# Fetching a stage's inputs in the stage before it, in a fused RWKV-7 and differential-attention layer

**Profile.** How to read it: one execution, slowest core, us unless ns; L and a number is a source line. 1 busy time by engine, 2 the same in 40 slices (tenths; PEclk the granted TensorE clock), 3 DMA queues, 4 the chain that set the end, 5 groups by cost and what they waited for, 6 DMA issues and landing times. The chain is left out here.

```text
span 3743.0 us, 56377 instructions
## 1 busy us (share of the span) xinstructions
PE 3479.2 (93%) x21081; PEld 2281.9 (61%) x21081; DVE 2335.3 (62%) x4283; ACT 1409.3 (38%) x2572; POOL 382.0 (10%) x679
## 2 busy tenths in 40 slices
PE   7999998799999997999999986899999959999998
PEld 5788886344444446777777773566777634444444
DVE  3555555799999944566665655777777734444443
ACT  3445444132332322222222204566666622323322
POOL 0343333000000002222222200000000000000000
PEclk9999999899999998999999998999999979999999
DMA  4353435522222224433333352300000041222121
GB/s 145 134 163 116 138 120 174 184 73 102 100 101 92 84 87 131 132 116 106 107 107 107 107 164 79 96 11 14 11 14 11 12 185 54 80 80 80 59 74 44
DMA packets 307944, 355.04 MB, mean 95 GB/s; under 512 B 122380, under 2 KB 234712, under 8 KB 305312
## 3 DMA queue, kind: packets, MB, share of 16 engines
q1 hardware_dynamic: 294304, 341.82, 27.8%
q10 hardware_dynamic: 13440, 10.49, 0.9%
HBM read 194.95 MB, written 157.29 MB: 94 GB/s over the span
## 5 line engine op out<-in xcount | busy, mean ns | idle before, releaser
L595 PE MATMUL cv_pj<-cv_uT,w 128*128 128x257 f32 (+1 forms) x2240 | 503.3, 382 | 0.0
L595 PEld LDWEIGHTS cv_pj<-cv_uT,w 128*128 128x128 f32 (+1 forms) x2240 | 410.4, 186 | 89.1 <-issue 21.8
L1592 PE MATMUL at_g<-at_kT,at_qz 64*128 64x512 f32 x1088 | 303.6, 634 | 30.8 <-DMA at_kT<-scratch_q_kT 25.5
L875 DVE TENSOR_TENSOR rs_tt<-rs_tt,rs_tmp 128x63 f32<-128x63 f32 (+31 forms) x315 | 288.9, 917 | 10.8
L873 DVE TENSOR_TENSOR rs_tmp<-rs_tt,rs_al 128x63 f32<-128x63 f32 (+31 forms) x315 | 284.2, 902 | 15.6 <-DMA rs_al<-scratch_ablk 6.0
L1615 PEld LDWEIGHTS at_pb<-at_v,at_attT 128*128 128x128 f32 x2176 | 249.8, 192 | 64.6 <-issue 47.0
L1544 DVE CUSTOM_DVE_ANT_0 at_sca<-at_g,at_nd 128x1024 f32<-128x1024 f32 (+1 forms) x144 | 167.8, 1166 | 183.5 <-PE at_g L1592 183.0
L1863 PE MATMUL fn_gb<-fn_wg,fn_hT 128*128 128x512 f32 x640 | 278.0, 592 | 1.7 <-ACT fn_hT L1722 1.7
L1863 PE MATMUL fn_hb<-fn_wo,fn_mixT 128*128 128x512 f32 x640 | 279.4, 594 | 0.3 <-ACT fn_mixT L1722 0.3
L1615 PE MATMUL at_pb<-at_v,at_attT 128*128 128x128 f32 x2176 | 265.1, 279 | 13.0 <-ACT at_attT L1502 13.0
L944 PE MATMUL rs_tm<-w,x_pair 128*128 128x512 f32 x480 | 214.1, 604 | 32.4 <-DMA rs_gains<-in_da_k_norm_dram 19.8
(11 more groups left out here) (256 smaller groups left out, 5773.7 us busy)
## 6 DMA issues: line engine op xcount, KB each, us to landing
un_pk<-scratch_packs SPq DMA_DIRECT2D x80, 640.0 KB, 3.9
scratch_packs<-cv_pk SPq DMA_DIRECT2D x19, 2048.0 KB, 6.7
w<-in_w_in_dram SPq DMA_DIRECT2D x6, 2048.0 KB, 12.0
x_pair<-in_x_dram SPq DMA_DIRECT2D x20, 512.0 KB, 3.6
scratch_uT<-cv_uT SPq DMA_DIRECT2D x5, 2048.0 KB, 7.9
scratch_ablk<-cv_ab SPq DMA_DIRECT2D x80, 128.0 KB, 3.6
rs_al<-scratch_ablk SPq DMA_DIRECT2D x5, 2048.0 KB, 8.9
scratch_gate<-rs_tok_out SPq DMA_DIRECT2D x40, 256.0 KB, 2.4
```

The costliest lines, as they stand in the source:

```text
L595: last = nc.tensor.matmul(pj[n % 3][0:r, 0:HALF], w[:, c, m * P:m * P + r], uT[b % 2][:, c, HALF * hf:HALF * hf + HALF], start=(c == 0), s ...
L875: last = nc.vector.tensor_tensor(target, target, part, ALU.add)
L1592: last = nc.tensor.matmul(gb[m][:, c * 512:(c + 1) * 512], qz[par][rows, h, :], kT[rows, h, at:at + 512], start=True, stop=True)
```

**Starting point.**

- time, median of three runs: 3749.05 us (3742.22 to 3749.46)
- the profiled execution, its own time: 3744.75 us
- its span in the trace: 3743.0 us
- PE busy: 3479.2 us (93%)
- DVE busy: 2335.3 us (62%)
- ACT busy: 1409.3 us (38%)
- DMA, mean rate: 95 GB/s

**Computes.**

```
def hybrid_layer(h, p_i, lam_init, prm):
    u = rmsnorm(h, prm['norm_pre'])
    proj = u @ prm['w_in']
...
    c = centred_conv(proj[..., :o0], prm['rw_conv_w'], prm['rw_conv_b'])
    y_rw = rwkv7_mixer(c, ...)
    y_rw = y_rw.astype(h.dtype) * jax.nn.silu(proj[..., o0:o1])
    y_da = diff_attention_mixer(proj[..., o1:o2], proj[..., o2:o3], proj[..., o3:o4], ...)
    y_da = y_da.astype(h.dtype) * jax.nn.silu(proj[..., o4:])
    h = h + jnp.concatenate([y_rw, y_da], axis=-1) @ prm['w_out']
    e = rmsnorm(p_i @ prm['ple_proj'], prm['ple_norm'])
    gate = jax.nn.sigmoid(h @ prm['ple_gate_w'] + prm['ple_gate_b'])
    return h + gate * e

# inside diff_attention_mixer, for each block of 128 queries:
        s = jnp.einsum('bqhmd,bkhmd->bhmqk', qb, k)
        s = s - slopes[None, :, None, None, None] * dist
        pr = jax.nn.softmax(s, axis=-1)
        att = pr[:, :, 0] - lam * pr[:, :, 1]
        return jnp.einsum('bhqk,bkhe->bqhe', att.astype(v.dtype), v)
```

**Patch.** Seven things are done. The last corners of cv go to a second buffer; rs waits for its constants after its second tile's products; in un the first-direction masks of the unit after the next come between the sums of the two heads; the chain's SyncE stream issues the short attention's queries, keys and values, VectorE its distances; the short attention's stream does the same for the long one, ahead of its own second query tile; the long attention's stream issues five inputs and three rows of the output stage once its stores are in; the short attention's transposes are issued one head earlier. The identity matrix is loaded once for the last four stages. The output stage fetches its first weight matrix in two halves and starts its second tile's mixing between them. The diff, cut to its core:

```diff
@@ -374,9 +376,9 @@
...
                 act.wait_ge(s["am_ready"], k + 1)
-                if k:
+                if k and k < NK - 1:
                     act.wait_ge(s["ab_stored"], 64 * k)
-                nc.scalar.copy(ab[:, :, h, :, :], am[h][:, :].rearrange("p (d q t) -> p d q t", d=2, q=NQ)).then_inc(s["am_evac"], 1)
+                nc.scalar.copy((ab if k < NK - 1 else ab_last)[:, :, h, :, :], am[h][:, :].rearrange("p (d q t) -> p d q t", d=2, q=NQ)).then_inc(s["am_evac"], 1)
...
@@ -925,7 +927,6 @@
...
-            pe.wait_ge(s["const"], 96)
             for t in range(NT):
...
@@ -943,6 +944,8 @@
...
                     last.then_inc(s["tm_ready"], 1)
+                if t == 1:
+                    pe.wait_ge(s["const"], 96)
                 if t:
...
@@ -1134,8 +1137,6 @@
...
                 m, jm, pm = nxt(n, j, par)
-                if more:
-                    masked(m, pm, 0)
                 dve.wait_ge(s["q_ready"], n + 1)
...
@@ -1155,11 +1156,14 @@
...
                     nc.vector.tensor_tensor(local_out[par][ys, 0, :], ob[h][ys, 192:192 + P], local_out[par][ys, 0, :], ALU.add).then_inc(s["sum_evac"], 1)
+                    if h == 0 and n + 2 < NI:
+                        masked(n + 2, par, 0)
...
             products(0, 0)
+            masked(1, 1, 0)
             chunks(dve, body)
...
@@ -1309,6 +1313,14 @@
...
                     sp.dma_start(cb[t % 4][:, d, :], carry_v[chunk[d]][d]).then_inc(s[f"carry{t % 4}"], 16)
+            sp.dma_start(ident[:, :], ident_d).then_inc(s["ident"], 16)
+            following.load(sp)
+            sp.wait_ge(s["ident"], 16)
+            following.landed(sp)
+
+        @block.gpsimd
+        def _(pool):
+            following.places()
...
@@ -1350,6 +1362,7 @@
...
                     nc.vector.tensor_tensor(ysum[:, c, :], yb[2 * (t % 2) + d][:, :], ysum[:, c, :], ALU.add).then_inc(s["y_evac"], 1)
+            following.distances(dve)
...
@@ -1370,7 +1383,68 @@
                 ins.then_inc(s["y_ready"], 1)
-def attention_phase(nc, name, first, count, q_kT, v_tok, o_tok, lam_d, ident_d):
+class Ahead:
+
+
+
+    def __init__(self, nc, ctx, name, first, count, q_kT, v_tok):
+        t0, S, HD = first * P, count * P, DA_HEADS
+        self.nc, self.S = nc, S
+        self.kT, self.v, self.q0, self.wide = [ctx.enter_context(nc.sbuf_tensor(f"{name}_{n}", shape, F32)) for n, shape in (
+            ("kT", [P, HD, S]), ("v", [P, count, DA_WIDTH]), ("qz0", [P, HD, P]), ("wide", [P, 2 * S - P]))]
+        self.s = {n: nc.alloc_semaphore(f"{name}_{n}") for n in ("k0", "k1", "k2", "k3", "v0", "v1", "v2", "v3", "q0", "wide0", "wide1")}
+        self.q_v = q_kT[0:DA_WIDTH, t0:t0 + S].rearrange("(h r) (c t) -> c r h t", r=P, t=P)
+        self.k_v = q_kT[DA_WIDTH:2 * DA_WIDTH, t0:t0 + S].rearrange("(h r) t -> r h t", r=P)
+        self.v_v = v_tok[t0:t0 + S].rearrange("(c p) n -> p c n", p=P)
+
+    def load(self, sp):
+        sp.dma_start(self.q0[:, :, :], self.q_v[0]).then_inc(self.s["q0"], 16)
+        for h in range(DA_HEADS):
+            sp.dma_start(self.kT[:, h, :], self.k_v[:, h, :]).then_inc(self.s[f"k{h}"], 16)
+        for h in range(DA_HEADS):
+            sp.dma_start(self.v[:, :, h * P:(h + 1) * P], self.v_v[:, :, h * P:(h + 1) * P]).then_inc(self.s[f"v{h}"], 16)
+
+    def landed(self, sp):
+        for n in ("q0", "k0", "k1", "k2", "k3", "v0", "v1", "v2", "v3"):
+            sp.wait_ge(self.s[n], 16)
+
+    def places(self):
+        self.nc.gpsimd.iota(self.wide[:, :], pattern=[[-1, 2 * self.S - P]], base=self.S - P, channel_multiplier=1,
+                            allow_small_or_imprecise_dtypes=True).then_inc(self.s["wide0"], 1)
+
+    def distances(self, dve):
+        dve.wait_ge(self.s["wide0"], 1)
+        self.nc.vector.scalar_tensor_tensor(self.wide[:, :], self.wide[:, :], -1.0, self.wide[:, :], ALU.mult, ALU.min).then_inc(self.s["wide1"], 1)
+
+
+class OutputAhead:
+
+
+
+    def __init__(self, nc, ctx, y, o_tok, local, gates, rows):
+        G = RW_WIDTH // P
+        self.yb, self.o, self.bonus, self.gt, self.ln_g, self.ln_b, self.subln = [ctx.enter_context(nc.sbuf_tensor(f"fn_{n}", shape, F32)) for n, shape in (
+            ("yb0", [P, 512]), ("o0", [P, 512]), ("bonus0", [P, G, P]), ("gt0", [P, 2, 512]), ("ln_g", [P, 512]), ("ln_b", [P, 512]), ("subln", [P, 512]))]
+        self.s = {n: nc.alloc_semaphore(f"fn_{n}") for n in ("in0", "rows")}
+        ln_g_d, ln_b_d, subln_d = rows[0:3]
+        self.mixed_from = ((self.yb[:, :], y[0]), (self.o[:, :], o_tok.rearrange("(c p) n -> c p n", p=P)[0]),
+                           (self.bonus[:, :, :], local.rearrange("(g c) p k n -> c k p g n", g=G)[0][1]),
+                           (self.gt[:, 0, :], gates[0].rearrange("(c p) n -> c p n", p=P)[0]), (self.gt[:, 1, :], gates[1].rearrange("(c p) n -> c p n", p=P)[0]))
+        self.row_from = ((self.ln_g[:, :], ln_g_d.broadcast_to([P, 512])), (self.ln_b[:, :], ln_b_d.broadcast_to([P, 512])),
+                         (self.subln[:, 0:P], subln_d.broadcast_to([P, P])))
+
+    def load(self, sp):
+        for dst, src in self.mixed_from:
+            sp.dma_start(dst, src).then_inc(self.s["in0"], 16)
+        for dst, src in self.row_from:
+            sp.dma_start(dst, src).then_inc(self.s["rows"], 16)
+
+    def landed(self, sp):
+        sp.wait_ge(self.s["in0"], 80)
+        sp.wait_ge(self.s["rows"], 48)
+
+
+def attention_phase(nc, name, first, count, q_kT, o_tok, lam_d, ident, here, following, output):
     S = count * P
...
@@ -1433,24 +1502,12 @@
...
         def _(sp):
-            sp.dma_start(ident[:, :], ident_d).then_inc(s["const"], 16)
             sp.dma_start(lv[:, :, :].rearrange("p a d -> p (a d)"), lam_d.rearrange("o a d -> o (a d)").broadcast_to([P, 4 * DA_DIM])).then_inc(s["const"], 16)
...
                 sp.dma_start(qz[par][:, :, :], q_v[n]).then_inc(s[f"q{par}"], 16)
-            load_q(0, 0)
-
-            def load_k(h):
-                sp.dma_start(kT[:, h, :], k_v[:, h, :]).then_inc(s[f"k{h}"], 16)
-
-            def load_v(h):
-                sp.dma_start(v[:, :, h * P:(h + 1) * P], v_v[:, :, h * P:(h + 1) * P]).then_inc(s[f"v{h}"], 16)
-            for h in range(3):
-                load_k(h)
-            load_v(0)
-            load_k(3)
-            for h in range(1, HD):
-                load_v(h)
+            if following:
+                following.load(sp)
             load_q(1, 1)
...
@@ -1462,11 +1519,16 @@
...
                 sp.wait_ge(s[f"stored{par}"], count * 8 + 16)
+            if output:
+                output.load(sp)
+                output.landed(sp)
+            if following:
+                following.landed(sp)
...
         def _(pool):
-            nc.gpsimd.iota(wide[:, :], pattern=[[-1, 2 * S - P]], base=S - P, channel_multiplier=1,
-                           allow_small_or_imprecise_dtypes=True).then_inc(s["wide0"], 1)
+            if following:
+                following.places()
...
@@ -1568,12 +1625,13 @@
...
             tiles(dve, body)
+            if following:
+                following.distances(dve)
...
             pe.sem_inc(s["pv_ready"], 2)
-            pe.wait_ge(s["const"], 32)
...
@@ -1593,19 +1651,27 @@
...
+            def turned(n, h):
+                pe.wait_ge(s["att_done"], n * 4 + h + 1)
+                for k in range(NB):
+                    pe.wait_ge(s["tp_evac"], n * (4 * NB) + NB * h + k + 1)
+                    for c in range(4):
+                        last = nc.tensor.transpose(tb[(k if NB > 1 else h) % 2][:, c * P:(c + 1) * P], sc0[h][:, (4 * k + c) * P:(4 * k + c + 1) * P], ident[:, :])
+                    last.then_inc(s["tp_ready"], 1)
+
             scores(0, 0, 0, 0, range(NG))
...
             scores(0, 0, 0, 2, [0])
+            if NB == 1:
+                turned(0, 0)
...
                 for h in range(HD):
-                    two, three = ahead(n, j, par, h, more, 2), ahead(n, j, par, h, more, 3)
-                    pe.wait_ge(s["att_done"], n * 4 + h + 1)
-                    for k in range(NB):
-                        pe.wait_ge(s["tp_evac"], n * (4 * NB) + NB * h + k + 1)
-                        for c in range(4):
-                            last = nc.tensor.transpose(tb[(k if NB > 1 else h) % 2][:, c * P:(c + 1) * P], sc0[h][:, (4 * k + c) * P:(4 * k + c + 1) * P], ident[:, :])
-                        last.then_inc(s["tp_ready"], 1)
+                    one, two, three = [ahead(n, j, par, h, more, d) for d in (1, 2, 3)]
+                    if NB > 1:
+                        turned(n, h)
+                    elif one:
+                        turned(one[0], one[3])
                     if two and NG > 1:
...
@@ -1675,17 +1742,15 @@
...
                     sp.dma_start(dst, src).then_inc(s[f"in{par}"], 16)
-            sp.dma_start(ident[:, :], ident_d).then_inc(s["ident"], 16)
-            load(0, 0)
-            sp.dma_start(subln[:, 0:P], subln_d.broadcast_to([P, P])).then_inc(s["rows"], 16)
```

(113 more changed lines are left out.)

**Estimate beforehand.** TensorE was taken to bound most of the kernel; 20 + 2 + 3 + 7 + 8.5 + 9 - 14 + 9 = 44.5 us gained, from 3749 to about 3704 us, 8 times in 10 between 3682 and 3727 us.

**Outcome.** Run time went up by 0.78%.

The changed kernel takes 3774.82 us (median; 3774.04 to 3775.46) beside 3745.64 us for the kernel before (3741.64 to 3749.46): the ratio is 1.0078, 95% interval 1.006 to 1.0095. It is slower by 0.8%, where the forecast was 3704 us.

| stretch | before, us | after, us | difference |
|---|---|---|---|
| start to last matmul of rs | 1409.89 | 1408.69 | -1.2 |
| to last matmul of un | 776.66 | 769.51 | -7.2 |
| to last matmul of ch | 63.91 | 63.36 | -0.6 |
| gap to first scores of at0 | 12.52 | 11.55 | -1.0 |
| at0, short attention | 66.89 | 126.34 | **+59.5** |

The account below looks back on a forecast made before the run.

Parts of the forecast that it names:

- the skew: Short attention: issuing transposes one head earlier takes most of its share of 13.0 us waiting for evacuated transposes, 9 us gained.
- a wait that goes as worth its length: Whole kernel: TensorE bounds most of it, so removing its wait gains the wait's length unless another engine is full there.
- The query tile behind the long sequence: Short attention: second query tile queued behind 8 MB taking 27 us, wanted about 13 us after the start; some 14 us lost.
- The units: Units: the 29.1 us wait for first masks goes, but copies come no earlier and take some back; 20 us gained.
- Ahead of the long attention: Start of the long attention: fetching keys early shortens a 13.0 us wait, the barrier stays; 8.5 us gained.
- Ahead of the short one: Start of the short attention: fetching keys early shortens a 12.5 us wait, the barrier stays; 7 us gained.
- the constants and the last corners: Projections: later wait for constants gains 2 us, as VectorE is nearly full in rs; second buffer for last corners gains 3 us.
- The output stage: Output stage: mixing between halves and rows scaled earlier take 9 of 22.3 us; inputs issued ahead give about nothing.
- The way to the other side: Strongest counter-case: masks hold the second sum back 0.6 us in 80 units, query tile stalls 30 us; about 3790 us; slower 0.02.

**Why the prediction was wrong.**

The forecast was 3704 us, a gain of 44.5 us; measured were 3774.82 us, a loss of 29 us. **The main cause is the skew, the issue of the short attention's transposes one head earlier.** Put alone into the kernel before, with nothing fetched ahead, it took the short attention from 66.89 to 119.89 us and the kernel from 3743.55 to 3797.6 us; taken out of the changed kernel, it left 3731.57 us, which is faster than before by 0.3%.

**The skew was forecast as a gain of 9 us; this is the step that failed.** TensorE waited 0.73 us in every head for ScalarE to copy the transposes out of PSUM, 11.7 us in the stage, and the forecast took that as time that other transposes could fill. It did not ask when the weights for those transposes are ready. One head before the change, from the timeline (start, length, engine, line):

```profile
2295.91 0.66 PE L1607 MATMUL at_tb<-at_ident,at_sca 128*128 128x128 f32 x4
...
2296.65 0.59 ACT L1502 COPY at_attT<-at_tb 128x512 f32<-128x512 f32 x1 [1.28 <-PE at_tb L1607]
...
2297.14 0.72 ACT L1486 ACTIVATE at_scb<-at_scb,at_nm 128x512 f32<-128x512 f32 x1
...
2297.29 1.16 PE L1615 MATMUL at_pb<-at_v,at_attT 128*128 128x128 f32 x8 [0.73 <-ACT at_attT L1502]
...
2297.98 0.17 DVE L1555 RECIPROCAL at_ri<-at_rs 128x2 f32<-128x2 f32 x1
...
2298.38 1.13 PE L1592 MATMUL at_g<-at_kT,at_qz 64*128 64x512 f32 x4
2298.44 0.75 DVE L1559 SCALAR_TENSOR_TENSOR at_sca<-at_scb,at_cf,at_sca 128x512 f32<-128x512 f32 x1
...
2299.44 0.66 PE L1607 MATMUL at_tb<-at_ident,at_sca 128*128 128x128 f32 x4
```

The transposes at 2295.91 are copied by ScalarE (L1502), which then takes the next head's exponential (L1486); VectorE combines that head (L1555 to L1559) until 2299.19, and its transposes begin at 2299.44. So the weights were ready 0.25 us before they were used. The visible bubble sat beside a chain through three engines that was as long as the head itself, 3.53 us: transposes moved earlier could only wait for their weights instead. The forecast took a wait that goes as worth its length unless another engine is full. No engine was full here (VectorE was busy for 43.1 and ScalarE for 38.1 of 66.9 us): the length of the chain was the limit.

It came out worse than an exchange of one wait for another, since the other engines kept their order. One head after the change:

```profile
2296.59 1.92 PE L1681 MATMUL at_pb<-at_v,at_attT 128*128 128x128 f32 x8
...
2298.44 1.28 PE L1650 MATMUL at_g<-at_kT,at_qz 64*128 64x512 f32 x4
2298.54 0.37 ACT L1572 ACTIVATE at_o<-at_pb,at_ri 128x128 f32<-128x128 f32 x1 [3.30 <-PE at_pb L1681]
2298.81 0.61 ACT L1540 COPY at_nd<-at_wide 128x512 f32<-128x512 f32 x1
...
2299.32 0.59 ACT L1563 COPY at_attT<-at_tb 128x512 f32<-128x512 f32 x1
2299.80 0.73 ACT L1545 ACTIVATE at_scb<-at_scb,at_nm 128x512 f32<-128x512 f32 x1
2300.03 0.69 DVE L1590 CUSTOM_DVE_ANT_0 at_sca<-at_g,at_nd 128x512 f32<-128x512 f32 x1 [4.40 <-PE at_g L1650]
...
2300.65 0.69 DVE L1590 CUSTOM_DVE_ANT_0 at_scb<-at_g,at_nd 128x512 f32<-128x512 f32 x1
...
2301.51 0.16 DVE L1601 RECIPROCAL at_ri<-at_rs 128x2 f32<-128x2 f32 x1
...
2301.96 0.75 DVE L1605 SCALAR_TENSOR_TENSOR at_sca<-at_scb,at_cf,at_sca 128x512 f32<-128x512 f32 x1
...
2302.76 1.11 PE L1659 MATMUL at_tb<-ident,at_sca 128*128 128x128 f32 x4 [3.05 <-DVE at_sca L1605]
```

TensorE now makes this head's product (2296.59) and the scores three heads on (2298.44) ahead of the next transposes. ScalarE must first bring out that product (L1572; the copy L1540 comes once in a query tile) before it copies the transposes (L1563) and takes the exponential (L1545); VectorE must first reduce those new scores (L1590, 2300.03 to 2301.34, and their maxima) before it combines (L1601 to L1605). Work that used to run beside the chain has become part of it, and TensorE stands still for 3.05 us before its transposes at 2302.76; a head takes about 7 us in place of 3.53. With VectorE's combination moved ahead of its reduction the wait fell to 1.83 us in a head and the kernel to 3751.9 us, which shows VectorE's share. ScalarE's share is read from the timeline; no run removed it.

**The slower matmuls are a consequence.** TensorE idle for 54.8 of 126.3 us was granted 0.64 of its 2.4 GHz level in the mean, and the product of one head took 1.92 us at a granted clock of 0.50, the lower level of 1.2 GHz, in place of 1.16 us at 1.00; slower matmuls are 19.7 us of the stage's 59.5 us. With the skew put alone into the kernel before the granted clock fell to 0.65 too. The Trainium skill, "TensorE: Matmul & The Clock Gate", section "What's actually happening", says that the clock follows how busy the engine has been; the trace agrees, with 0.88 granted before and 0.64 after for the same instructions. The forecast had no such term: it priced a wait at its length.

**The query tile behind the long sequence: the mechanism was right, and the size partly by luck.** The short attention's second query tile was issued behind the long sequence's keys and values, 8 MB, and a loss of 14 us was forecast. With the skew undone TensorE waited 11.7 us for the tile, and with the tile issued first as well the kernel went from 3731.57 to 3718.66 us, 12.9 us. The two parts of the estimate were both short and partly cancelled: the tile was wanted 17.7 us after the stage's first scores in the kernel before, where 13 were put down, and it came after 30 us, where 27 were put down. Moreover the stage became 14.9 us shorter with the tile first, of which about 3 us were faster matmuls, at a granted clock of 0.85 in place of 0.79; the forecast had no such term. The issue of the tile itself began only 22 us after the stage's start, as the four loads of values ahead of it took 18.90 us to issue. The Trainium skill, "DMA: Bandwidth & Descriptors", section "Queues, rings and completion order", says that each DMA engine consumes its ring in order; the trace agrees in that the wait for the tile, issued last, ended 30 us after the stage began, when the 8 MB had gone; the first 22 us of that went by ahead of its issue. In the changed kernel the wait for the tile was only 6.0 us: with the skew in place TensorE came to it later.

**The units: a gain of 20 us was forecast, 7.2 us came.** Here VectorE's first masks were moved between its sums of the two heads. TensorE's wait for the first masks did go, 29.1 us, and 13.3 us for the second masks fell to 1.4 us. But VectorE's stream in one unit after the change reads:

```profile
2112.51 0.73 DVE L1155 SCALAR_TENSOR_TENSOR kept<-un_ob,un_fp,un_ad 64x192 f32<-64x192 f32 x2 [1.42 <-PE un_ob L1260]
...
2113.84 1.16 DVE L1128 TENSOR_TENSOR un_su<-un_sc,un_mask 128x448 f32<-128x448 f32 x2 [0.27 <-PE un_sc L1188]
2115.03 0.76 DVE L1155 SCALAR_TENSOR_TENSOR kept<-un_ob,un_fp,un_ad 64x192 f32<-64x192 f32 x2
...
2116.03 0.60 DVE L1143 COPY un_tt<-un_xq 64x128 f32<-64x128 f32 x2
```

The masks (L1128) wait 0.27 us for their scores between the two sums, and the copies of the solved blocks (L1143) end 4.12 us after the first sum began; before the change they ended 3.63 us after it. TensorE needs these copies next and waits 0.40 us for them in each unit, 33.4 us in all. The forecast saw that the copies come no earlier, and priced too little of it: of TensorE's 44.3 us of waits for VectorE in this stage 34.8 us were left, most of them at another instruction.

**The boundaries.** Ahead of the long attention 8.5 us were forecast and 8.9 us came. Ahead of the short one 7 us were forecast and 1.0 us came: the chain's stream must see the prefetched data landed before the barrier. From the chain's last matmul to the first instruction of the next stage 11.0 us passed, before the change 5.4 us. SyncE's waits at the end of the chain:

```profile
SPq L1409 <- DMA at_v<-scratch_v_tok: 5.6, 4, 3.0
...
SPq L1409 <- DMA at_kT<-scratch_q_kT: 0.4, 1, 0.4
```

SyncE waited 5.6 us for the values, so the landing had moved from behind the barrier to ahead of it; this is read from the trace, and no run tested it. In the projections 5 us were forecast for the constants and the last corners, and 1.2 us came: TensorE's wait at the start fell from 19.8 to 15.3 us, and its waits for VectorE rose from 16.8 to 21.4 us, as the full VectorE let expect. The output stage gave 11.5 us inside and 1.3 us at its start, where 9 us were forecast; TensorE's waits for the mixing fell from 22.3 to 13.3 us, the 9 us of the forecast.

Apart from the skew the forecast was a gain of 35.5 us, and the kernel without it gained 12.0 us: right in direction, too large above all by the units (12.8 us) and the short attention's start (6 us). The way to the other side that the forecast named, about 3790 us, lay near the measured time but for other reasons: it had the masks wait 0.6 us in each unit and the query tile stall for 30 us, where 0.27 us in the unit shown and 6.0 us were measured, and it left the skew out.

**What to carry to other kernels.**

A bubble on the busiest engine can be filled only if the filling work's inputs are ready at that time: look for who releases it and how long before, not only at the bubble's length; here the next weights were ready 0.25 us before use. Moving one engine's stream by one step without moving the streams that feed it pulls their other work into the chain, so read the order of all of them before a skew. When inputs are fetched ahead, issue first what the current stage still needs, and ask on which side of the barrier the landing is awaited.

**What the runs showed that was not expected.**

Waits of TensorE in a stage of short bursts cost more than their length: 39.8 us of added idle time came with 19.7 us of slower matmuls, the granted clock going from 0.88 to 0.64. And transfers that stand ahead can hold up the issue of the next one: four value loads of 1 MB took 18.90 us to issue, where the four key loads just before them took 2.14 us. In the kernel before, the long sequence's first three key loads took 1.45 us to issue together, and the fourth, of the same size but behind four such loads, 10.36 us. How much may stand ahead before an issue is held, no run shows.
